# Two experts of a routed layer worked off last and normalised outside the stored rows

### What does this kernel compute?

```python
g_idx = jnp.argmax(g_logits, axis=-1)                 # a group of 8 experts
top_v, top_i = lax.top_k(e_in, TOP_K)                 # two experts in it
w = jax.nn.softmax(top_v, axis=-1) * jnp.max(g_prob, axis=-1, keepdims=True)
for e in range(N_EXPERTS):
    he = jax.nn.silu(t @ w_g[e]) * (t @ w_u[e])
    y = y + combine[:, e:e + 1] * (he @ w_d[e])
...
hp = layer_norm(DN_ALPHA * hp + ff, ln2_g[l], ln2_b[l])
```

### Which lines change?

Pair 14 (experts 28 and 29) leaves the unrolled part, which now has pairs 0 to 13, and follows as "late" behind the loop. Its rows are not scattered into the planes. The planes are zeroed early in the kernel, by nine DMAs from an array of zeros, behind the chunk `gv1`. Behind the loop the stored rows are read back and normalised while the late pair is computed. For the late rows GpSimd gathers what the two planes hold for the same rows; VectorE adds both, a product with the 0/1 matrix `same` adds the late pair's own rows (a row may sit in both of its experts), and the sum is normalised in its 128 slots. Two indirect DMAs then write it over the stored output rows, once the five stores have landed. In the loop the turning of a pair's rows stands at the head of a step, where before it stood at the end of the step ahead.

```diff
+STATIC = 14
+LATE = 14
...
+                if n == "gv1":
+                    for i in range(2 * TQ // P):
+                        sp.dma_start(y_d[i * P:i * P + P, :], A["zero"]).then_inc(y_zeroed, 16)
...
-            for g in range(NSLOT, FIXED):
+            for g in range(NSLOT, STATIC):
...
+            last = [expert(LATE, a) for a in range(2)]
+            pair_gate_up_in("late", last)
+            pair_down_in("late", last)
             sp.wait_ge(loop_done, 1)
             for i in range(TILES):
...
             pool.sem_inc(loop_done, 1)
+            pool.wait_ge(late_idx_ready, 1)
+            for n, rows in enumerate((tbi[:, 0, LATE:LATE + 1], late_idx[:, 0:1])):
+                pool.indirect_dma_start(out=Xg[:, n, :], out_offset=None, in_=y_d[:, :],
+                                        in_offset=bass.IndirectOffsetOnAxis(ap=rows, axis=0),
+                                        bounds_check=2 * TQ - 1, oob_is_err=False).then_inc(late_in, 16)
+            pool.wait_ge(y_ready, TILES + 1)
+            pool.wait_ge(y_out, 16 * TILES)
+            for dst, rows, n in ((O[0][0], tbi[:, 0, LATE:LATE + 1], SEQ),
+                                 (O[1].rearrange("b t d -> (b t) d"), late_idx[:, 1:2], NS)):
+                pool.indirect_dma_start(out=dst, out_offset=bass.IndirectOffsetOnAxis(ap=rows, axis=0),
+                                        in_=Xg[:, 0, :], in_offset=None, bounds_check=n - 1, oob_is_err=False)\
+                    .then_inc(late_out, 16)
...
             with dve.Fori(FIXED, pairs) as g:
-                dve.wait_ge(y_rows, g)
+                dve.wait_ge(y_rows, turn_no(g))
+                drain_xt(g)
                 dve.tensor_copy(wsel[:, 0:1], tbw[:, bass.ds(g, 1)]).then_inc(w_ready, 1)
                 gate(g)
                 dve.wait_ge(w_ready, g + (1 - FIXED))
                 scaled(g, wsel[:, 0:1])
-                drain_xt(g + 1)
+            last = dve.value_load(lst[0:1, 129:130], min_val=FIXED, max_val=MAX_PAIRS - 1)
+            drain_xt("late")
+            gate("late")
...
             dve.wait_ge(ln_in, 96)
+            dve.wait_ge(late_in, 32)
+            other = Xg[:, 0, :]
+            link(dve.tensor_tensor(other, other, Xg[:, 1, :], ALU.add))
             for i in range(TILES + 1):
+                if i == 1:
+                    scaled("late", tbw[:, LATE:LATE + 1])
...
+                else:
+                    for x in range(2):
+                        half = slice(512 * x, 512 * x + 512)
+                        dve.wait_ge(late_full, x + 1)
+                        ins = dve.scalar_tensor_tensor(other[:, half], psum[x][:, :], 1.0, other[:, half], ALU.mult, ALU.add,
+                                                       accum_out=late_sum[:, x:x + 1])
...
             with pe.Fori(FIXED, pairs) as g:
+                turn_x(g)
                 gate_up(g)
                 turn_a(g)
                 down(g)
-                turn_x(g + 1)
+            turn_x("late")
+            gate_up("late")
+            turn_a("late")
+            down("late")
+            pe.wait_ge(same_ready, 1)
+            pe.wait_ge(y_rows, turn_no("late", last) + 1)
+            for x in range(2):
+                pe.matmul(psum[x][:, :], same, Yt[:, 0, 512 * x:512 * x + 512], start=True, stop=True).then_inc(late_full, 1)
```

More of the change, by code:

```diff
@@ L214, in layout @@
     assert at["XT"] % 32 == 0 and at["rowhot"] + 4 * 10 * P <= at["const"] + 4 * CONST["cmask"][0]
-    inside("hT", [("y0", TILES * D)])
+    at["y0"] = at["wgu2"]
+    assert at["y0"] + 4 * TILES * D <= at["wd2"] + DN
     inside("osb", [("y1", TILES * D)])
-    inside("h1", [("junk2", D)])
+    at["junk2"] = at["wgu3"]
+    inside("const", [("tables_kept", 384), ("diag", P), ("same", P)])
+    assert at["same"] + 4 * P <= at["const"] + 4 * CONST["bias"][0]
     return at
@@ L322, in decoder_kernel @@
         y0, y1, junk2 = sb("y0", [P, TILES, D]), sb("y1", [P, TILES, D]), sb("junk2", [P, D])
+        diag, same = sb("diag", [P, P]), sb("same", [P, P])
+        late_idx = ctx.enter_context(nc.sbuf_tensor("late_idx", [P, 2], i32))
+        late_sum, late_sq, late_std, late_tok = (small[:, 226:229], small[:, 229:230], small[:, 230:232], small[:, 232:234])
         lst = ctx.enter_context(nc.sbuf_tensor("lst", [1, 132], i32))
@@ L442, in decoder_kernel @@
         loop_done = sem("loop_done")
+        y_zeroed = sem("y_zeroed")
+        wg_last = sem("wg_last")
+        diag_ready, same_full, same_ready = sem("diag_ready"), sem("same_full"), sem("same_ready")
+        late_idx_ready, late_in, late_full, late_out = sem("late_idx_ready"), sem("late_in"), sem("late_full"), sem("late_out")
         OUTS = [0]
@@ L517, in use, with turn_no @@
         def use(g, n):
-            return (g % n, g // n) if isinstance(g, int) else (FIXED % n, g + (FIXED // n - FIXED))
+            if isinstance(g, str):
+                return FIXED % n, FIXED // n
+            return (g % n, g // n) if isinstance(g, int) else (STATIC % n, g + (STATIC // n - FIXED))
         def x_place(g):
-            return (g % NX, g // NX) if isinstance(g, int) else (FIXED % NX, g + (FIXED // NX - FIXED))
+            return use(g, NX)
         def y_place(g):
-            return (g % NY, g // NY) if isinstance(g, int) else (FIXED % NY, g + (FIXED // NY - FIXED))
+            return use(g, NY)
+        def turn_no(g, last=None):
+            if isinstance(g, str):
+                return last
+            return g if isinstance(g, int) else g + (STATIC - FIXED)
         def wait_y_free(eng, g):
+            if isinstance(g, str):
+                eng.wait_ge(loop_done, 1)
+                return
             n, k = y_place(g)
@@ L573, in _, with gate_up_part @@
             wo_half_in(1)
-            def gate_up_part(e, n, a, part):
+            def gate_up_part(e, n, a, part, second=wg_in2):
                 kcs = slice(4 * part, 4 * part + 4)
@@ L579, in gate_up_part @@
                     src = A[w][0][e, :, :].rearrange("e (p k) f -> p (e k) f", p=P)[:, kcs, :]
-                    sp.dma_start(wgu[n][a][:, half, kcs], src).then_inc(wg_in2 if part else wg_in[n], 16)
+                    sp.dma_start(wgu[n][a][:, half, kcs], src).then_inc(second if part else wg_in[n], 16)
             def gate_up_in(e, n, a):
@@ L621, in pair_gate_up_in @@
                     for a in range(2):
-                        gate_up_part(experts[a], n, a, part)
+                        gate_up_part(experts[a], n, a, part, wg_last if isinstance(g, str) else wg_in2)
             def pair_down_in(g, experts):
@@ L639, in _ @@
                     pair_down_in(g - 1, [expert(g - 1, a) for a in range(2)])
-            pair_down_in(FIXED - 1, [expert(FIXED - 1, a) for a in range(2)])
+            pair_down_in(STATIC - 1, [expert(STATIC - 1, a) for a in range(2)])
             sp.wait_ge(list_ready, 1)
@@ L732, in hold, with gather @@
                     pool.sem_inc(pool_held, 1)
-            def gather(g, rows):
-                n, _ = x_place(g)
+            def gather(n, rows):
                 pool.indirect_dma_start(out=Xg[:, n, :], out_offset=None, in_=h1_d[:, :],
@@ L743, in send @@
                 n, _ = y_place(g)
-                pool.wait_ge(y_rows, g + 1)
+                pool.wait_ge(y_rows, turn_no(g) + 1)
                 hold(g)
@@ L748, in send @@
                                         bounds_check=2 * TQ - 1, oob_is_err=False).then_inc(y_sent[n], 16)
+            columns = list(range(STATIC)) + [FIXED, LATE]
             for g in range(NX):
                 gather(g, tbi[:, 0, g:g + 1])
-            for g in range(FIXED):
+            pool.wait_ge(y_zeroed, 16 * (2 * TQ // P))
+            for g in range(STATIC):
                 send(g, tbi[:, 1, g:g + 1])
-                if g + NX <= FIXED:
-                    gather(g + NX, tbi[:, 0, g + NX:g + NX + 1])
+                if g + NX < len(columns):
+                    c = columns[g + NX]
+                    gather((g + NX) % NX, tbi[:, 0, c:c + 1])
             pairs = pool.value_load(lst[0:1, 128:129], min_val=FIXED + 1, max_val=MAX_PAIRS)
             with pool.Fori(FIXED, pairs) as g:
-                n, k = x_place(g)
-                pool.wait_ge(gathered[n], k * 16 + 16)
                 wait_y_free(pool, g)
@@ L765, in _ @@
                 send(g, idx[:, 1, 0:1])
-                gather(g + 1, idx[:, 0, 1:2])
-                n, k = y_place(g)
-                pool.wait_ge(y_sent[n], k * 16 + 16)
+                n, k = x_place(g)
+                gather(n, idx[:, 0, 1:2])
+                y, m = y_place(g)
+                pool.wait_ge(y_sent[y], m * 16 + 16)
+                pool.wait_ge(gathered[n], k * 16 + 32)
                 hold(g)
             pool.sem_inc(loop_done, 1)
+            pool.wait_ge(late_idx_ready, 1)
[10 more added lines that the diff above has]
+                    .then_inc(late_out, 16)
+            pool.wait_ge(late_out, 32)
             pool.wait_ge(out_done, 16 * OUTS[0])
```

(108 more changed lines are left out.)

### What does the profiler show before the change?

The page is one execution under the profiler, slowest core; times in us unless marked ns, Lnnn a source line. Parts: engine busy times, 40 slices in busy tenths (PEclk is TensorE's granted clock), DMA queues, the critical chain, the costliest instruction groups (busy, mean ns, idle before and its releaser), DMA issues.

```text
span 931.4 us, 12859 instructions
## 1 busy us (share of the span) xinstructions
PE 827.0 (89%) x5348; PEld 643.5 (69%) x5348; DVE 408.5 (44%) x790; ACT 275.7 (30%) x532; POOL 73.7 (8%) x96
## 2 busy tenths in 40 slices
PE   2899999999899999999999999997999878778850
PEld 2799999788677878899999997877533323233320
DVE  5546635677734666732313156558022211212128
ACT  6476112333434336522222233111211101101113
POOL 1202100000001110000000001000111010110010
PEclk8999999999999999999999999998899989989885
DMA  9341622010324332222222165149999999999946
GB/s 318 108 136 51 219 76 85 1 46 1 91 52 141 122 118 75 83 69 91 69 91 68 46 226 192 46 157 397 349 410 419 418 421 420 421 420 421 414 151 236
DMA packets 67560, 178.73 MB, mean 192 GB/s; under 512 B 7312, under 2 KB 42352, under 8 KB 56096
## 3 DMA queue, kind: packets, MB, share of 16 engines
q1 hardware_dynamic: 55984, 144.46, 41.3%
q0 software_dynamic: 10832, 31.04, 9.6%
q10 hardware_dynamic: 688, 2.43, 0.7%
HBM read 165.34 MB, written 21.36 MB: 200 GB/s over the span
## 4 chain that ended last, share of the span: by engine, by line
PE 66%; SPq 13%; DVE 9%; DMA 7%; ACT 4%; issue 1%; POOL 0%; POOLq 0%; ACTq 0%; DVEq 0%
PE bank L1729 15%; PE bank L1731 15%; PE bank L1730 15%; SPq L585 9%; PE bank L2119 6%; SPq L589 4%; DMA wgu<-in_w_exp_up 4%; PE bank L2143 2%; PE bank L1939 1%; PE bank L1839 1%; DVE ring L1175 1%; DMA ring<-in_w_out 1%; PE bank L1959 1%; PE bank L1968 1%; DMA ring<-in_w_q 1%
## 5 line engine op out<-in xcount | busy, mean ns | idle before, releaser
L1729 PE MATMUL bank<-hT,ring 128*128 128x288 f32 (+4 forms) x608 | 183.8, 302 | 9.1 <-POOL osb L670 6.7
L1731 PE MATMUL bank<-hT,ring 128*128 128x288 f32 (+4 forms) x608 | 181.4, 298 | 0.0
L2119 PE MATMUL bank<-wgu,XT 128*64 128x512 f32 x512 | 125.5, 646 | 31.8 <-DMA wgu<-in_w_exp_up 30.1
L1729 PEld LDWEIGHTS bank<-hT,ring 128*128 128x128 f32 (+1 forms) x608 | 114.8, 189 | 15.5 <-issue 11.9
L2119 PEld LDWEIGHTS bank<-wgu,XT 128*64 128x64 f32 x512 | 43.8, 148 | 111.2 <-issue 109.2
L1731 PEld LDWEIGHTS bank<-hT,ring 128*128 128x128 f32 (+1 forms) x608 | 115.0, 189 | 0.6
L1175 DVE TENSOR_TENSOR ring<-ring,ring 128x2048 fp32r<-128x2048 f32 (+2 forms) x32 | 66.9, 2091 | 100.0 <-ACT ring L833 99.9
L833 ACT ACTIVATE ring<-ring 128x2048 fp32r<-128x2048 f32 (+2 forms) x32 | 55.1, 1724 | 109.0 <-PE bank L1731 109.0
L1730 PE MATMUL bank<-hlo_r,ring 128*128 128x288 f32 x240 | 71.2, 297 | 0.0
L1661 DVE TENSOR_TENSOR act<-bank,sil 128x256 f32<-128x256 f32 x16 | 6.8, 425 | 146.3 <-PE bank L2129 138.1
L1730 PE MATMUL bank<-osb,ring 128*128 128x296 f32 (+4 forms) x224 | 67.9, 303 | 0.0
(11 more groups left out here) (361 smaller groups left out, 1523.2 us busy)
## 6 DMA issues: line engine op xcount, KB each, us to landing
wd<-in_w_exp_down SPq DMA_DIRECT2D x32, 1024.0 KB, 25.8
wgu<-in_w_exp_gate SPq DMA_DIRECT2D x28, 1024.0 KB, 26.2
wgu<-in_w_exp_up SPq DMA_DIRECT2D x28, 1024.0 KB, 27.8
ring<-in_w_in SPq DMA_DIRECT2D x17, 1024.0 KB, 5.2
ring<-in_w_in SPq DMA_DIRECT2D x8, 512.0 KB, 4.6
s<-in_state_gla POOLq DMA_DIRECT2D x4, 1024.0 KB, 6.1
out<-s POOLq DMA_DIRECT2D x4, 1024.0 KB, 5.1
ring<-in_w_gla_br SPq DMA_DIRECT2D x4, 1024.0 KB, 5.3
```

The source lines that it names most:

```text
L1729: pe.matmul(out, sh, mh, start=first, stop=False)
L1731: return pe.matmul(out, sl, mh, start=False, stop=last)
L2119: ins = pe.matmul(bk[t, :].rearrange("p (h f) -> p h f", h=2), XT[:, kc, t], wgu[n][a][:, :, kc, :], start=(kc == 0), stop=(kc == KC - 1))
```

### What were the times without the change?

| | before |
|---|---|
| median of three runs | 937.71 us |
| profiled execution, its own time | 932.99 us |
| its span in the trace | 931.4 us |
| busy: TensorE, VectorE, ScalarE, GpSimd | 89%, 44%, 30%, 8% |
| DMA traffic from 700 to 885 us | about 420 GB/s |
| gate-up of pair 14, of pair 15 | 865.50 to 875.53, 884.84 to 891.92 |
| end of pair 15's scaling | 898.46 |
| its scatter landed | 902.32 |
| first rows of the planes read back | 907.48 |
| end of the last normalisation on VectorE | 927.86 |

### What happened to the run time?

The kernel now needs 1.4% more time.

The changed kernel takes 948.59 us (median of four runs, 946.4 to 948.87) against 936.55 us of the kernel before beside it: a ratio of 1.0139 with a 95% interval of 1.0107 to 1.0171. It is slower, by about 12 us. The profiled execution took 948.87 us, with a span of 946.9 us against 931.4 us.

The account below looks back on a forecast made before the run. The expert weights' stream bounds up to about 885 us, then a chain to the last store: VectorE starts near 900, works 28.0 us, 6.8 us follow, span near 934.8 against 931.4; forecast 941 us, 934 to 947.

Parts of the forecast that it names:

- Pair 15 no longer overlaps: In the loop: pair 15's gate-up starts near 873, takes 10 us; rows ready near 889.5, scattered by 893.3.
- VectorE starts near 900: Behind the late gate-up (ends near 897.6): VectorE starts normalising once both gathers land, 7.5 us earlier than 907.58.
- VectorE's added work: In the tail: addition 1.2 us, late pair's scaling 1.5, sixth normalisation near 5.0; 28.0 us in all, ending near 928.
- The last scatters: At the end: after five stores land (2.6 us), two scatters in turn; 6.8 us behind VectorE's end instead of 3.5.
- The zeroing stays hidden: Early in the kernel: zeroing the planes stays hidden and adds nothing to the span.

### Why was the prediction wrong?

I forecast 941 us, most likely within half a per cent, from a span of 934.8 us; measured were 948.6 us and a span of 946.9 us. The main cause of the slowdown is that the late rows' own handling costs more than the overlap gives: with all of it left out, and the reordering and the zeroing kept, the kernel took 932.6 us, a ratio of 0.9963 (0.9928 to 0.9998), against 1.0139 of the whole change. In the traces it has three parts: a wait of VectorE for gathers (6.5 us beyond the 5.0 us that the first rows read back took to come in), VectorE's added work (6.9 us), and GpSimd's work behind VectorE's end (8.2 us more than before). With the first and the last taken away the whole loss was gone; the added work isn't separated in the times.

- *Pair 15 no longer overlaps: gate-up near 873, for 10 us.* Right: 873.68, for 9.82 us. But its down product took 5.35 us instead of 3.65, at a granted clock of 0.76 of the full 2.4 GHz between 885 and 892 us, a mean of the two levels. In two variants' traces with the same stop it took 3.65 us, so this is chance and no fixed cost of the change. The scatter landed near 895.7 instead of 893.3, and the read-back waited until 896.2 for a gather that GpSimd issues behind the scatter, a wait that the change brought in and the sum left out. The stop itself turned out to matter little: with pair 15's rows turned ahead of it, gate-up began 6.9 us earlier, and the read-back only 1.6 us, since GpSimd's scatter and gather then ran beside the weights' stream and took 7.8 and 7.6 us instead of 3.0 and 2.2.
- *VectorE starts near 900, once the two gathers of the late rows are in, instead of at 907.58.* This step failed. It started at 908.00. Of the 8 us, 3 came from the later end of pair 15 and 5 from the gathers, which took 8.0 and 9.1 us beside the read-back, where I had given them some 5 us at most. The whole lead of the read-back (6.1 us) was lost in that wait. With the wait moved behind the five tiles, VectorE started at 899.7 and the kernel took 942.6 us, though by times alone that isn't separated from the change. With GpSimd's end mended too, and a read-back issued at 896.2 as in the changed kernel, VectorE started at 901.1. The Trainium skill, "DMA: Bandwidth & Descriptors", section "Queues, rings and completion order", says that a DMA engine takes turns between the queues that have work, a packet at a time. The traces agree with a sharing, though none shows the single turns: a scatter of GpSimd's lands in 3.0 us when the weights have run out and in 8.2 us beside them.
- *VectorE's added work: 7.7 us, 28.0 in all.* Right within 0.8 us: 27.2 us in all, 6.9 more than before.
- *The last scatters: 6.8 us from VectorE's end to the span's end.* This step failed too. The scatters landed 6.1 us behind VectorE's end, but then GpSimd's closing drain of 5.3 us followed, 11.75 us in all. It wasn't in the sum, though the kernel before has it as well (5.05 us, from 902.9 on, hidden). That it isn't the scatters' finishing was shown by leaving them out: a drain of 5.13 us still stood last, and the kernel took 944.3 us. With GpSimd allowed to end early as well, it took 938.8 us.
- *The zeroing stays hidden.* Nothing speaks against it, but one trace is a coarse measure: pair 13's gate-up started at 849.79 with the zeroing in place, 0.9 us later than before, and among the variants, which all have the zeroing, that start lies between 844.18 and 852.99. The kernel with the overlap alone, which has the zeroing too, was not slower than before.

The terms add up: 8.0 (gathers and pair 15's later end) - 0.8 (VectorE's work) + 4.9 (end) = 12.1 us, the distance from 934.8 to 946.9. With both failed terms mended at once, the gathers' wait behind the tiles and GpSimd's end early (which leaves the late rows unwritten), the kernel took 933.5 us against 936.2 us of before, a ratio of 0.9981 (0.9952 to 1.001). So even without them the change would have been about even.

### What carries over to other kernels?

Before work is moved past the last stage, price what finishes it there: each part lands behind the end that was there before, and the engine that issues last brings its own closing time with it. A wait put first in an in-order engine's program takes the lead from everything behind it, so wait for data where it is used. And look at the lines that close the program on each engine: a drain that is hidden in one kernel is on the path in the next.

### What did the runs show of the hardware?

- GpSimd's drain at the end of these programs takes 5.05 to 5.38 us in all eight traces (before, after and six variants), at once behind its scatters or 38 us behind its last DMA; SyncE's takes 13 ns, and those of the other engines 0.3 to 3.8 us. All these kernels had used GpSimd for indirect DMAs; whether the drain is as long without them was not tried. The Trainium skill, "VectorE: DVE Perf Modes", section "The DRAIN you can't avoid", gives the drains that the runtime puts into a program's preamble and postamble as about 12 ns on all five engines. The drains here stand at a line of the kernel itself, and no run shows whether they are of that kind: SyncE's agrees with that figure, GpSimd's does not.
- An indirect DMA of 128 rows needs nearly three times as long beside a full queue of another engine: scatters 8.2 us beside the weights (about 420 GB/s) and 3.0 us behind them, and pair 15's own scatter 7.8 us when it was issued while the weights still came at 410 GB/s.
- With gathers beside a read-back, its first rows were not held up: VectorE began on them 5.0 us behind their issue, as before. The gathers were issued 1.05 us later than these rows, and the rest of the read-back did come later: a median of 8.5 us for a DMA of 512 KB, against 7.3 us with the late rows' handling left out and 6.5 us in the kernel before.
